# Expert rows gathered for two experts at a time, with the empty rows left out

## The edit

Row numbers are built as 512 minus the token, and turned back with 512 - x, so that an empty place becomes 512 in place of 0, which lies beyond the bound of the gather (511). Even experts' numbers stand in partitions 0 to 63 and odd ones' in 64 to 127, and one gather fetches the rows of two experts into all 128 partitions of one of three buffers. GpSimd clears the three buffers once in the routing stage. The transposes read either half of the partitions. The overflow loop is adapted in the same way.

```diff
-    put("tok", np.arange(128.0)[:, None] + 128 * np.arange(4)[None])
+    put("tok", S - np.arange(128.0)[:, None] - 128 * np.arange(4)[None])
...
-        self.idx, self.ov = sb("idx", [64, NBLK], U32), k.at("ov", [1, 1 + NOV], 229280, I32)
+        self.idx, self.more, self.ov = sb("idx", [128, NE // 2], U32), sb("idxo", [64, NOV], U32), k.at("ov", [1, 1 + NOV], 229280, I32)
...
-        self.raw, self.xg = mix.oh, sb("xg", [128, 4, D])
+        self.raw, self.xg = mix.oh, sb("xg", [128, 3, D])
+        sb("rpad2", [128, D])
...
         self.bank["pick"] = b = k.pair()
-        for j in range(8):
-            ins = k.mm(k.ps[0:64, b, 0:NBLK], self.R[:, j, :], self.B[:, j, :], j == 0, j == 7)
-        ins.then_inc(self.pick.next(), 1)
         for h in range(2):
             for j in range(8):
-                k.mm(k.ps[64 * h:64 * h + 64, b + 1, NBLK:NBLK + NE // 2], self.R[:, j, :], self.B[:, j, h:NE:2], j == 0, j == 7)
+                ins = k.mm(k.ps[64 * h:64 * h + 64, b, 0:NE // 2], self.R[:, j, :], self.B[:, j, h:NE:2], j == 0, j == 7)
+        ins.then_inc(self.pick.next(), 1)
+        for j in range(8):
+            k.mm(k.ps[0:64, b + 1, NBLK:NBLK + NOV], self.R[:, j, :], self.B[:, j, NE:NBLK], j == 0, j == 7)
...
             G.dma_start(k.vrow[128 * i:128 * i + 128, :], self.sent[:, i, :]).then_inc(self.rows[i].landing(), 16)
+        G.wait_ge(*self.rturn.at(4))
+        G.memset(self.xg, 0.0).then_inc(self.cleared.next(), 1)
...
-        V.tensor_copy(self.idx, k.ps[0:64, b, 0:NBLK]).then_inc(self.indexed.next(), 1)
-        V.tensor_copy(self.tokens, k.ps[0:64, b, 0:NBLK]).then_inc(self.given.next(), 1)
+        V.tensor_scalar(self.idx, k.ps[:, b, 0:NE // 2], -1.0, float(S), MUL, ADD).then_inc(self.indexed.next(), 1)
+        V.tensor_scalar(self.pair, k.ps[:, b, 0:NE // 2], -1.0, float(S), MUL, ADD).then_inc(self.given.next(), 1)
...
-        k.P.wait_ge(*self.got[e % 4].at(16 * (e // 4 + 1)))
+        q, p = e // 2, slice(64 * (e % 2), 64 * (e % 2) + 64)
+        k.P.wait_ge(*self.got[q % 3].at(16 * (q // 3 + 1)))
         for x in range(8):
-            ins = k.tr(k.ps[:, b, 64 * x:64 * x + 64], self.xg[0:64, e % 4, 128 * x:128 * x + 128])
+            ins = k.P.transpose(k.ps[:, b, 64 * x:64 * x + 64], self.xg[p, q % 3, 128 * x:128 * x + 128], k.ident[p, p])
...
     def first_pool(self):
+        self.k.G.wait_ge(*self.route.cleared.at(1))
         self.k.G.wait_ge(*self.route.indexed.at(1))
-        for e in range(4):
-            self.gather_pool(e)
+        for q in range(3):
+            self.gather_pool(q)
 
     def pool(self):
         k, G = self.k, self.k.G
-        for e in range(4, NE):
-            G.wait_ge(*self.xturn.at(e - 3))
-            self.gather_pool(e)
-
-    def gather_pool(self, e):
+        for q in range(3, NE // 2):
+            G.wait_ge(*self.xturn.at(2 * (q - 3) + 2))
+            self.gather_pool(q)
+
+    def gather_pool(self, q):
         k = self.k
-        k.G.indirect_dma_start(out=self.xg[0:64, e % 4, :], out_offset=None, in_=k.vrow,
-                               in_offset=bass.IndirectOffsetOnAxis(ap=self.idx[:, e:e + 1], axis=0),
-                               bounds_check=S - 1, oob_is_err=False).then_inc(self.got[e % 4].landing(), 16)
+        k.G.indirect_dma_start(out=self.xg[:, q % 3, :], out_offset=None, in_=k.vrow,
+                               in_offset=bass.IndirectOffsetOnAxis(ap=self.idx[:, q:q + 1], axis=0),
+                               bounds_check=S - 1, oob_is_err=False).then_inc(self.got[q % 3].landing(), 16)
```

More of the change, by code:

```diff
@@ L1518, in __init__ @@
         self.R, self.B, self.G = sb("rR", [128, 8, 64]), sb("rB", [128, 8, NBLK]), sb("rG", [128, 8, NBLK])
-        self.tokens, self.pair, self.gates = sb("rtok", [64, NBLK]), sb("rpair", [128, NE // 2]), sb("rgates", [128, NBLK])
+        self.tokens, self.pair, self.gates = sb("rtok", [64, NOV]), sb("rpair", [128, NE // 2]), sb("rgates", [128, NBLK])
         self.row, self.rt = sb("rrow", [128, S]), sb("rroot", [128, 4])
-        self.idx, self.ov = sb("idx", [64, NBLK], U32), k.at("ov", [1, 1 + NOV], 229280, I32)
+        self.idx, self.more, self.ov = sb("idx", [128, NE // 2], U32), sb("idxo", [64, NOV], U32), k.at("ov", [1, 1 + NOV], 229280, I32)
         self.ovf = sb("rovf", [1, NOV])
@@ L1540, in __init__ @@
         self.rows = [sig.pdma(f"rows{i}") for i in range(4)]
+        self.cleared = sig.pool("cleared")
         self.bank = {}
@@ L1580, in pe @@
         ins.then_inc(self.pick.next(), 1)
-        k.give((b, b + 1), self.given.at(3))
+        k.give((b, b + 1), self.given.at(4))
     def row_pe(self, i):
@@ L1767, in place_dve @@
         V.wait_ge(*self.pick.at(1))
-        V.tensor_copy(self.idx, k.ps[0:64, b, 0:NBLK]).then_inc(self.indexed.next(), 1)
-        V.tensor_copy(self.tokens, k.ps[0:64, b, 0:NBLK]).then_inc(self.given.next(), 1)
+        V.tensor_scalar(self.idx, k.ps[:, b, 0:NE // 2], -1.0, float(S), MUL, ADD).then_inc(self.indexed.next(), 1)
+        V.tensor_scalar(self.pair, k.ps[:, b, 0:NE // 2], -1.0, float(S), MUL, ADD).then_inc(self.given.next(), 1)
         V.wait_ge(*self.pick.at(2))
-        V.tensor_copy(self.pair, k.ps[:, b + 1, NBLK:NBLK + NE // 2]).then_inc(self.given.next(), 1)
+        over = k.ps[0:64, b + 1, NBLK:NBLK + NOV]
+        V.tensor_scalar(self.more, over, -1.0, float(S), MUL, ADD).then_inc(self.given.next(), 1)
+        V.tensor_scalar(self.tokens, over, -1.0, float(S), MUL, ADD).then_inc(self.given.next(), 1)
         V.tensor_copy(self.gates, k.ps[:, b + 1, 0:NBLK]).then_inc(self.given.next(), 1)
@@ L1801, in __init__ @@
         sig = k.sig
-        self.got = [sig.pdma(f"got{i}") for i in range(4)]
+        self.got = [sig.pdma(f"got{i}") for i in range(3)]
         self.xturn, self.hturn, self.into, self.outof = sig.pe("xturn"), sig.pe("hturn"), sig.pe("into"), sig.pe("outof")
@@ L1988, in first_pool @@
     def first_pool(self):
+        self.k.G.wait_ge(*self.route.cleared.at(1))
         self.k.G.wait_ge(*self.route.indexed.at(1))
-        for e in range(4):
-            self.gather_pool(e)
+        for q in range(3):
+            self.gather_pool(q)
     def pool(self):
         k, G = self.k, self.k.G
-        for e in range(4, NE):
-            G.wait_ge(*self.xturn.at(e - 3))
-            self.gather_pool(e)
-    def gather_pool(self, e):
+        for q in range(3, NE // 2):
+            G.wait_ge(*self.xturn.at(2 * (q - 3) + 2))
+            self.gather_pool(q)
+    def gather_pool(self, q):
         k = self.k
-        k.G.indirect_dma_start(out=self.xg[0:64, e % 4, :], out_offset=None, in_=k.vrow,
-                               in_offset=bass.IndirectOffsetOnAxis(ap=self.idx[:, e:e + 1], axis=0),
-                               bounds_check=S - 1, oob_is_err=False).then_inc(self.got[e % 4].landing(), 16)
+        k.G.indirect_dma_start(out=self.xg[:, q % 3, :], out_offset=None, in_=k.vrow,
+                               in_offset=bass.IndirectOffsetOnAxis(ap=self.idx[:, q:q + 1], axis=0),
+                               bounds_check=S - 1, oob_is_err=False).then_inc(self.got[q % 3].landing(), 16)
 class Overflow:
     def __init__(self, k, st, route):
-        self.k, self.route, self.idx, self.ov = k, route, route.idx, route.ov
+        self.k, self.route, self.idx, self.ov = k, route, route.more, route.ov
         sb = lambda name, shape, dt=F32: st.enter_context(k.nc.sbuf_tensor(name, shape, dt)).ap()
@@ L2057, in pool @@
         k, G = self.k, self.k.G
-        G.wait_ge(*self.picked.at(1))
+        G.wait_ge(*self.picked.at(2))
         G.indirect_dma_start(out=self.xg, out_offset=None, in_=k.vrow,
@@ L2100, in dve @@
         k, V = self.k, self.k.V
-        V.tensor_copy(self.ix, self.idx[:, bass.ds(j + NE, 1)]).then_inc(self.picked.next(), 1)
-        V.tensor_copy(self.tk, self.route.tokens[:, bass.ds(j + NE, 1)]).then_inc(self.picked.next(), 1)
+        V.memset(self.xg, 0.0).then_inc(self.picked.next(), 1)
+        V.tensor_copy(self.ix, self.idx[:, bass.ds(j, 1)]).then_inc(self.picked.next(), 1)
+        V.tensor_copy(self.tk, self.route.tokens[:, bass.ds(j, 1)]).then_inc(self.picked.next(), 1)
         V.tensor_copy(self.gt, self.route.gates[0:64, bass.ds(j + NE, 1)]).then_inc(self.picked.next(), 1)
@@ L2106, in dve @@
         V.wait_ge(*self.silu.at(1))
-        V.wait_ge(*self.picked.at(3))
+        V.wait_ge(*self.picked.at(4))
         V.scalar_tensor_tensor(out=self.hb[:, 1, :], in0=self.hb[:, 0, :], scalar=self.gt, in1=k.ps[0:64, 2, :], op0=MUL,
```

## The program it belongs to

```python
D_MODEL, SEQ, N_EXPERTS, TOP_K, EXPERT_FF = 1024, 512, 32, 2, 512

def hierarchical_moe(v2d, w_rg, b_rg, w_re, b_re, w_e_in, w_e_out):
    ...                                  # router: g_idx, top_i, gate
    expert_id = (g_idx[:, None] * EXPERTS_PER_GROUP + top_i).astype(jnp.int32)
    ...                                  # rows sorted by expert into blocks, empty places filled up
    def run(args):
        tok_b, e = args
        xb = v_pad[tok_b]                # the gathered rows
        hu = xb @ w_e_in[e]              # 1024 -> 2 x 512
        a, u = jnp.split(hu, 2, axis=-1)
        return (jax.nn.silu(a) * u) @ w_e_out[e]   # 512 -> 1024
    ...
    ys = ys * rows_w[:, None].astype(ys.dtype)
    out = jnp.zeros((T + 1, D), ys.dtype).at[rows_tok].add(ys)
```

## Where the time went without the edit

| | |
|---|---|
| time, median of 3 runs | 2808.13 us (2806.22 to 2808.79) |
| span of the profiled execution | 2804.3 us |
| PE / DVE / ACT / POOL busy | 94% / 46% / 32% / 6% |
| q1 (weights): packets, MB, share of 16 engines | 71856, 357.14, 35.1% |
| q0 (gathers and others of GpSimd) | 5712, 24.30, 2.5% |

### Its profile

How to read it: one execution, slowest core, us unless ns; L and a number is a source line. 1 busy time by engine, 2 the same in 40 slices (tenths; PEclk the granted TensorE clock), 3 DMA queues, 4 the chain that set the end, 5 groups by cost and what they waited for, 6 DMA issues and landing times. The chain is left out here.

```text
span 2804.3 us, 37893 instructions
## 1 busy us (share of the span) xinstructions
PE 2630.8 (94%) x15898; PEld 2035.6 (73%) x15898; DVE 1295.0 (46%) x2273; ACT 888.7 (32%) x1319; POOL 160.6 (6%) x216
## 2 busy tenths in 40 slices
PE   8999999999799888999999999999999999799997
PEld 6778788777533333338999999878888785688885
DVE  4446666534333333346444456544545434544444
ACT  3334444333111111114322133244444322431322
POOL 0000000000100000000000000040312400000000
PEclk9999999999799999999999999999999999899998
DMA  3012111132799999992222222311111122222221
GB/s 140 16 69 65 57 57 57 60 112 84 292 383 398 393 396 397 398 400 87 88 91 91 85 73 77 107 51 56 57 50 57 57 81 101 86 95 98 91 92 58
DMA packets 78456, 385.76 MB, mean 138 GB/s; under 512 B 9176, under 2 KB 9432, under 8 KB 53072
## 3 DMA queue, kind: packets, MB, share of 16 engines
q1 hardware_dynamic: 71856, 357.14, 35.1%
q0 software_dynamic: 5712, 24.30, 2.5%
q10 hardware_dynamic: 720, 1.90, 0.2%
HBM read 372.67 MB, written 10.62 MB: 137 GB/s over the span
## 5 line engine op out<-in xcount | busy, mean ns | idle before, releaser
L207 PE MATMUL ps<-uh,ringr 128*128 128x264 f32 (+1 forms) x2256 | 558.7, 343 | 21.0 <-DVE ringr L532 13.7
L207 PEld LDWEIGHTS ps<-uh,ringr 128*128 128x128 f32 x2256 | 370.5, 191 | 68.5 <-issue 16.5
L207 PE MATMUL ps<-buh,ringr 128*128 128x512 f32 (+1 forms) x1312 | 348.1, 352 | 15.0 <-ACT hg L1156 9.1
L207 PE MATMUL ps<-uTr,ringr 128*128 128x512 f32 (+1 forms) x1136 | 352.7, 347 | 0.0
L532 DVE TENSOR_TENSOR ringr<-ring,ringr 128x1024 fp32r<-128x1024 f32 (+1 forms) x217 | 260.4, 1209 | 146.3 <-ACT ringr L526 145.8
L207 PEld LDWEIGHTS ps<-buh,ringr 128*128 128x128 f32 x1312 | 219.4, 189 | 47.4 <-issue 15.3
L526 ACT CAST ringr<-ring 128x1024 fp32r<-128x1024 f32 (+1 forms) x217 | 221.1, 1034 | 101.9 <-DMA ring<-in_w_fi 45.8
L207 PEld LDWEIGHTS ps<-uTr,ringr 128*128 128x128 f32 x1136 | 199.2, 190 | 23.2 <-issue 3.1
L207 PE MATMUL ps<-rmore,exT 128*64 128x512 f32 x736 | 180.3, 616 | 28.1 <-DMA rmore<-in_w_ein 26.6
L1986 DVE TENSOR_TENSOR hT<-hT,ps 128x512 f32<-128x512 f32 x128 | 87.8, 687 | 224.5 <-PE ps L207 223.5
L207 PE MATMUL ps<-ful,ringr 128*128 128x264 f32 (+1 forms) x648 | 170.8, 324 | 0.0
(11 more groups left out here) (470 smaller groups left out, 4435.4 us busy)
## 6 DMA issues: line engine op xcount, KB each, us to landing
rmore<-in_w_ein SPq DMA_DIRECT2D x92, 1024.0 KB, 29.5
rmore<-in_w_eout SPq DMA_DIRECT2D x48, 1024.0 KB, 29.6
ring<-in_w_ein SPq DMA_DIRECT2D x36, 1024.0 KB, 30.0
ring<-in_w_fi SPq DMA_DIRECT2D x54, 512.0 KB, 3.8
fmore<-in_w_fi SPq DMA_DIRECT2D x34, 512.0 KB, 3.8
ring<-in_w_hg SPq DMA_DIRECT2D x32, 512.0 KB, 3.9
ring<-in_w_eout SPq DMA_DIRECT2D x16, 1024.0 KB, 29.8
ring<-in_w_out SPq DMA_DIRECT2D x32, 512.0 KB, 3.9
```

Source lines behind the costliest of these rows:

```text
L207: return self.P.matmul(out, lhsT, rhs, start=start, stop=stop, skip_group_check=True)
```

## Timing with the edit

Change in run time: -1.5%.

The changed kernel takes 2766.8 us (median of 4 runs, 2765.2 to 2767.7) against 2807.6 us before (median of 4 runs, 2806.22 to 2808.79); the ratio is 0.9853, with a 95% interval of 0.984 to 0.9866. That is 40.8 us less where 8.6 us less was forecast, and it lies outside the range given.

The account below looks back on a forecast made before the run. The prediction took DMA bytes to bound the expert stage. From 2808.1 us, less 9 for empty rows, plus 1 at the start, it reached 2800, with a little more possible from same-row reads: 2799.5 us, range 2793.5 to 2807.

Parts of the forecast that it names:

- Bytes are time here: Expert stage: DMA engines set the time at 394 to 396 GB/s, as long as PE can give back some of 37.8 us.
- The term for the gathers: Expert stage: 32 gathers of 64 rows, 2048 rows of 4 KB, 8.39 MB, charged by bytes at 395 GB/s.
- The empty rows: Gathers in the expert stage: 4.19 MB no longer moved, 10.6 us at 395 GB/s, of which PE catches say 9 us.
- The pairing priced at nothing: Gather issue on POOL: sixteen issues of 0.93 us fewer cost nothing, since POOL idles 383.3 us waiting for PE.
- TensorE would still wait about 27 us: Expert stage: PE would wait about 27 us in place of 37.8 us, so it isn't the new limit.
- The additions at the start: Routing and first gather: perhaps 1 us longer wait, clearing might slow routing by a microsecond; 1 us taken off for both.
- The way to the other side: Gathers: out-of-bounds rows still cost DMA time, later first gather and slowed routing add 3 us: 2811 us; slower chance 0.10.
- A hot row as a small extra: Gathers before: 1024 reads of one same row could be dearer than others, adding a little more gain.

Follow-up runs that it names:

- run 1024: Not a run's label: in "over the whole run 1024 packets of 4 KB are gone" the number counts packets, and the run is the whole kernel execution.

## Looking back

### Why the prediction was wrong

**The main cause.** In the kernel before, a gather of 64 rows into partitions 0 to 63 held up the stream of weights: an 8 KB weight packet took 461 ns while the gather ran and 320 ns away from it, and a gather of 0.262 MB cost the stream 0.675 MB. The change lets each gather land in both halves of the partitions; weight packets then take 314 to 316 ns throughout, and a gather costs 0.284 MB for 0.257 MB of its own. With the pairs alone, all 2048 rows still fetched, the kernel took 2777.05 us in place of 2807.2 for the kernel before, timed beside it, so 30.2 of the 40.8 us belong to the pairing. That it is the partitions and not the number or size of the gathers is shown by 32 gathers of 64 rows placed in partitions 32 to 95: weight packets 315 ns, stream of weights 512.3 us long in place of 539.4. Placed in 64 to 127 they were as dear as in 0 to 63 (469 ns, 2805.26 us, the kernel before beside it 2805.56). The placement across the middle needed dearer work on TensorE (the rows turned by matrix products in place of transposes), and the kernel took 2797.99 us; with the same products and the rows back in 0 to 63 it took 2811.93 us, the packets 459 ns and the stream 540.9 us. The Trainium skill has a structure that fits, on its page "SBUF — State Buffer", in the section "Door 1: The DMA port swizzle": partitions 0 to 63 are reached by 8 of the 16 DMA ports and 64 to 127 by the other 8. Worked out from the table of ports in that section of the Trainium skill, partitions 32 to 95 reach all 16. The three placements agree with that map (461 and 469 ns in one half, 315 ns across both), but the trace shows neither ports nor which DMA engine carried a packet, so the ports as the reason are not shown.

**"Bytes are time here": right for the weights, wrong for the gathered rows.** The prediction took the 394 to 396 GB/s that the profile shows in stretches of 100 us as the rate of the stream and charged a row its bytes. In slices of 7.5 us the kernel before runs at about 421 GB/s and dips to about 366 with each gather. The term for the gathers was mis-sized: a row in the half-width gather cost 2.6 times its bytes. That dip could have been read before the run, from a finer cut of the same stretch.

**The empty rows: near in number, in part by luck.** The prediction gave 10.6 us for the 4.19 MB of empty rows that would no longer be moved, and said that TensorE would gain 9 of them. On top of the pairing the empty rows were worth 10.3 us (2777.05 to 2766.8), and their bytes at 420 GB/s are 10.0 us. But the prediction priced rows of the kernel before, and there the same rows were worth more than twice that: with the rows left out and the gathers still of 64 rows into partitions 0 to 63 the kernel took 2783.72 us, 23.5 us less than the 2807.2 beside it. The number was met only because the pairing had already made a row cost no more than its bytes.

**The pairing priced at nothing: this step failed.** The prediction saw in it only half as many issues by an idle GpSimd, and 1 us of delay at the start. The pairing was worth 30.2 us, nearly all of what the forecast lacked. The prediction never asked where the rows land.

**TensorE would still wait about 27 us: wrong, for the same reason.** The waits for weights fell from 37.8 to 6.9 us. The prediction also took those 37.8 us as all that could be given back, and the gain was 40.8. Beyond its shorter waits TensorE was busy 6.7 us less over the whole profile (2630.8 to 2624.1). Before, its granted clock fell to the lower of its two levels (1.2 in place of 2.4 GHz) in four short stretches between 765 and 1225 us, 13.6 us together, and after in none. By estimate that is 6.8 us of work lost at half the clock, close to the 6.7; no run tested this part by itself.

**The additions at the start: small, as predicted.** The prediction allowed 1 us in all from a longer wait for the first gather (7.1 us before) and from the clearing of the buffers. TensorE waits 6.3 us for the first gather of two experts, and the clearing takes 2.7 us of GpSimd ahead of it. The 1 us taken off for them was not needed.

**The way to the other side: not taken.** The prediction's strongest rival was that rows out of bounds would still cost their DMA time. They are not moved. The bytes of GpSimd's queue fell from 24.30 to 20.11 MB over the run, and 4.19 MB are 1024 rows of 4 KB.

**A hot row as a small extra: refuted.** The prediction allowed a little more since 1024 reads hit one row, and after the result I took this for the main cause. With the empty places fetched from different rows in place of one, 32 gathers of 64 rows took 2806.15 against 2807.2 us, and 16 gathers of 128 rows 2777.14 against 2777.05 us.

### What to carry to other kernels

Where a full stream of transfers sets the time, look at where a small transfer beside it lands: here a gather of 0.262 MB in one half of the partitions (0 to 63 or 64 to 127) cost the stream 2.6 times its bytes, and spread over both halves about its bytes. Pairing two such transfers into 128 partitions is one way, a placement across the middle another. Cut the rate of a DMA-bound stretch into slices shorter than the gap between the small transfers before taking its mean for a limit: a rate that dips in step with them can hide a cost beyond their bytes. And check what the remedy does to the next engine: with the rows across the middle, turning them was dearer, TensorE was 99.6% busy, and the kernel gained 0.3% (2797.99 us against 2805.56) though the stream was 27 us shorter.

### What the runs showed of the hardware

- A gather of 64 rows into one half of the partitions slows weight packets to 459 to 469 ns from 314 to 320 ns, and its own 4 KB packets to 222 to 225 ns from 162 to 163 ns. If the loaded half alone set the pace of the whole stream, a gather would cost twice its bytes, 0.524 MB; 0.675 to 0.693 MB were measured. The packets too say that it is not the loaded half alone: each 1 MB weight chunk sends 64 of its 128 packets of 8 KB to either half, yet in the kernel before, of 760 weight packets that started well inside 17 gathers (0.3 us or more from the first and the last row), none took under 376 ns. With rows in partitions 32 to 95, 99% of such packets took under 350 ns. Why packets for the other half are slowed as well stays open.
- A row left out by the bounds check leaves a 4-byte packet (the small packets took 10 ns on average with 16 gathers, 13 with 32): over the whole run 1024 packets of 4 KB are gone, and packets under 512 B rose by 768, from 9176 to 9944 (1024 more, less 256 for the 16 gathers that are gone, at 16 each). With 32 gathers kept and the rows left out they rose by 1024, to 10200.
- Reading one 4 KB row of DRAM for all empty places, on average 64 times in a gather of 128 rows, costs no more than reading different rows (2777.05 against 2777.14 us; 2807.2 against 2806.15 us with gathers of 64).
- TensorE's granted clock, as the mean of the 100 us stretches from 850 to 1050 us, was 0.98 of full speed before, with TensorE busy 87.5 to 90.0 of 100 us, and 1.00 after, with 99.6 busy. Cut finer, it stood before at the upper of its two levels (2.4 GHz) but for short falls to the lower (1.2 GHz). This is one of them, and the stretch ahead of it:

```profile
886.50:999.00 112.50, 98.40 (x468) 35.74 (x466) 37.26 (x55) 15.42 (x24) 6.49 (x7) 1.00 1.02 396
999.20:1002.40 3.20, 3.20 (x9) 0.84 (x6) 0.00 (x0) 0.00 (x0) 0.00 (x0) 0.50 1.02 425
```

After, the stage from 760 to 1226 us has none:

```profile
760.00:1226.00 466.00, 451.97 (x2156) 172.88 (x2152) 171.97 (x250) 79.30 (x119) 12.86 (x13) 1.00 1.00 414
```
